# The first loads of a two-stream decoder trunk: the second stream's x, the constants and retention's tables are issued later

**Profile.** The page is one execution under the profiler, slowest core; times in us unless marked ns, Lnnn a source line. Parts: engine busy times, 40 slices in busy tenths (PEclk is TensorE's granted clock), DMA queues, the critical chain, the costliest instruction groups (busy, mean ns, idle before and its releaser), DMA issues.

```text
span 3545.7 us, 54546 instructions; the slowest of 8 cores (3535.3 to 3545.7 us)
## 1 busy us (share of the span) xinstructions
PE 3130.7 (88%) x19104; PEld 1470.1 (41%) x19104; DVE 1459.3 (41%) x2637; ACT 1076.9 (30%) x1829; POOL 708.9 (20%) x916
## 2 busy tenths in 40 slices
PE   5999789778999987799989998888799999768996
PEld 2444334334444443344444443333344444323443
DVE  2217444543141158731231275445411521877213
ACT  1114332342131147421231143334311311673112
POOL 1012122220120124400210222223102102233011
PEclk9999898779999998899999998888899999988998
DMA  7442344544434423334464424444344344231441
GB/s 154 72 72 49 115 98 90 131 106 72 72 54 78 72 40 58 62 50 74 92 155 72 78 42 133 128 123 116 71 72 72 60 72 66 47 58 33 73 72 55
DMA packets 106955, 284.59 MB, mean 80 GB/s; under 512 B 16320, under 2 KB 16960, under 8 KB 106432
## 3 DMA queue, kind: packets, MB, share of 16 engines
q0 software_dynamic: 53280, 191.13, 32.0%
q1 hardware_dynamic: 53408, 89.98, 7.7%
HBM read 427.51 MB, written 44.65 MB: 133 GB/s over the span
## 4 chain that ended last, share of the span: by engine, by line
PE 80%; DVE 5%; issue 5%; DMA 4%; ACT 4%; SPq 0%; POOL 0%; DVEq 0%; ACTq 0%; POOLq 0%
PE ps L716 80%; DMA s_regC<-sret 2%; DVE s_xa L751 2%; DMA s_xa<-xT 1%; ACT s_regC L745 1%; ACT s_fp L745 1%; DMA ret_s<-s_regC 1%; ACT s_xb L745 1%; DVE s_regC L756 1%; ACT L745 1%; PE ps L726 1%; ACT s_regB L745 1%; DVE s_fp L1551 0%; SPq L156 0%; DVE s_regB L756 0%
## 5 line engine op out<-in xcount | busy, mean ns | idle before, releaser
L716 PE MATMUL ps<-s_xb,s_wb 128*128 128x512 bf16 (+1 forms) x10944 | 1739.3, 317 | 166.0 <-ACT s_xb L745 90.4
L716 PEld LDWEIGHTS ps<-s_xb,s_wb 128*128 128x128 bf16 x10944 | 820.1, 98 | 1072.8 <-issue 243.8
L156 POOL DMA_DIRECT2D s_wb<-wts x370 | 202.9, 548 | 1974.6 <-PE ps L716 1820.8
L745 ACT ACTIVATE s_sa<-ps 128x512 bf16<-128x512 f32 (+2 forms) x376 | 219.0, 583 | 1005.7 <-PE ps L716 1005.5
L716 PE MATMUL ps<-s_regB,s_wb 128*128 128x32 bf16 (+1 forms) x3856 | 510.0, 283 | 7.8 <-ACT s_fp L745 4.6
L716 PE MATMUL ps<-s_regA,s_wb 128*128 128x512 bf16 x1928 | 448.9, 381 | 44.0 <-DVE s_regA L751 38.9
L716 PEld LDWEIGHTS ps<-s_regB,s_wb 128*128 128x128 bf16 x3856 | 251.4, 98 | 270.1 <-issue 38.5
L751 DVE TENSOR_TENSOR s_regB<-ps,s_sa 128x512 bf16<-128x512 f32 (+2 forms) x200 | 131.4, 657 | 547.5 <-PE ps L716 526.9
L751 DVE TENSOR_TENSOR s_regA<-ps,s_sa 128x512 bf16<-128x512 f32 x176 | 121.7, 692 | 456.4 <-PE ps L716 449.1
L745 ACT ACTIVATE s_zq<-s_xa 128x512 bf16<-128x512 f32 x192 | 121.1, 631 | 591.8 <-DVE s_xa L756 478.0
L716 PEld LDWEIGHTS ps<-s_regA,s_wb 128*128 128x128 bf16 x1928 | 180.9, 98 | 250.4 <-issue 53.3
(11 more groups left out here) (115 smaller groups left out, 2139.6 us busy)
## 6 DMA issues: line engine op xcount, KB each, us to landing
s_wb<-wts POOLq DMA_DIRECT2D x354, 512.0 KB, 5.3
s_regC<-sret SPq DMA_DIRECT2D x128, 256.0 KB, 3.8
ret_s<-s_regC SPq DMA_DIRECT2D x128, 256.0 KB, 2.5
s_xa<-xT SPq DMA_DIRECT2D x32, 256.0 KB, 9.6
yT<-s_regA SPq DMA_DIRECT2D x16, 256.0 KB, 3.8
yT<-s_regB SPq DMA_DIRECT2D x16, 256.0 KB, 2.2
s_wb<-wts POOLq DMA_DIRECT2D x8, 416.0 KB, 5.0
s_regC<-rot SPq DMA_DIRECT2D x2, 1056.0 KB, 22.8
```

The source lines that it names most:

```text
L156: self.prog[eng].append(("o", lambda e, o=out, i=in_: e.dma_start(out=o, in_=i), d.h, 16))
L716: ins = e.matmul(out, l, r, start=(start and i == 0), stop=(stop and i == n - 1))
L745: return e.activation(out=out, in_=in_, func=func, **kw)
```

**Starting point.**

| What | Value |
|---|---|
| median of 3 runs | 3546.13 us (3545.93 to 3552.31) |
| the profiled execution | 3547.24 us, span 3545.7 us on its slowest core |
| spans of the 8 cores | 3535.3 to 3545.7 us |
| PE (matmul) busy | 3130.7 us, 88% of the span |
| DVE, ACT, POOL busy | 41%, 30%, 20% of the span |
| DMA | 80 GB/s over the span; q0 (weights) 32.0%, q1 7.7% of 16 engines' span |
| mean granted TensorE clock of the slowest core | 0.925 |

**Task.**

```python
def swiglu(x, w_in, w_out):
    g, u = jnp.split(x @ w_in, 2, axis=-1)
    return (jax.nn.silu(g) * u) @ w_out

# first operation of layer 0, then retention
x = layer_norm(ALPHA * x + 0.5 * swiglu(x, ffn1_w_in[layer], ffn1_w_out[layer]),
               ln_g[layer, 0], ln_b[layer, 0])
m, s = retention_mixer(x, pos, ret_states[j], ret_w_in[j], ret_gn_g[j], ret_w_out[j])
x = layer_norm(ALPHA * x + m, ln_g[layer, 1], ln_b[layer, 1])
```

**Change tried.** The constants' loads (`ptab`, `ctab`) and everything else in `init` are emitted after the first stream's seventh cast (`xb0[6]`) was emitted. The second stream's loads of x and the sample columns' load, in the first group alone, are emitted after the first `ffn_evac`, and wait on the chip for its product, which VectorE writes. The buffers of `regC`, which `pre()` sets up for retention and for RG-LRU in each group, get the write of product 12 of the first stream as one more wait; retention's tables (`rot`) and states are loaded into them.

```diff
         def init():
+            yield ths[0].xb0[6]
             yield Dma("sync", ptab_t[:], ptab_d[:, :], ptab_b, True, 100)
             yield Dma("sync", ctab_t[:], ctab_d[:, :], ctab_b, True, 500)
             yield mset("dve", ones_t[:], 1.0 / D, (ones_b,))
...
+        gate = {"ev": Ev()}
+
         def loadx(th, g, kc, exb, exa):
             ci, c0 = th.ci, th.c0
             xs = xa_t[:, kc, c0:c0 + CN]
             o = xcols(g, ci)
+            if g == 0 and ci == 1:
+                yield gate["ev"]
+                xa_b[ci][kc].r["gate"] = gate["tok"]
             yield Dma("sync", xs, xT_d[:, kc, o:o + CN], xa_b[ci][kc], True, 256)
...
         def loadxS(g, exb, exa):
             xs = xa_t[:, :, PG:T]
             o = xcols(g, 2)
+            if g == 0:
+                yield gate["ev"]
+                xa_b[2].r["gate"] = gate["tok"]
             yield Dma("sync", xs, xT_d[:, :, o:o + SCOL], xa_b[2], True, 128)
...
         def ffn_evac(th, j, ig, iu, h, hb, ev):
...
             ev.on = True
+            if not gate["ev"].on:
+                gate["tok"] = hb.w
+                gate["ev"].on = True
...
             if pre is not None:
+                regC.legacy[("e", "dve")] = hb[12].w
                 pre()
```

**Forecast.** The first half-step is bound by TensorE in steady state, 7.31 us per pair of items, and starved before. Start losses fall from 41.3 to about 24.5 us, a gain near 17 us, giving 3529 us, range 3520 to 3539.

**After the run.** New time over old: 0.9959, so close to no change.

The changed kernel took 3537.88 us as the median of 12 runs beside 3550.97 us for the kernel before. Both medians hold some runs that were disturbed on one die, so the comparison goes by the undisturbed ones: the ratio is 0.9959, 95% interval 0.9948 to 0.9971, which is 14.6 us faster (10.3 to 18.5 us of 3551 us).

A forecast was written before the change was run, and what follows sets the result against it.

The forecast's parts named there:

- The wait is filled: TensorE's start: six to eight first-stream items, about 3.5 us each, go ahead of the second stream, filling its 16.05 us wait.
- Weights at about 3.1 us per item: Weight loads at the start: 3.1 us per 512 KB item, just under TensorE's 3.5 us, so weights come in time.
- The first matmul hardly moves: TensorE's start stays near 19.5 us: constants leave the queue (2 to 3 us), but 3.84 us of clears probably precede the eighth cast.
- The second stream's x lands near 45 us: Second stream's load at the start: its 2.1 MB take 8 us more and land near 45 us, when TensorE comes to it.
- 2 to 4 us are lost to late weights or x: TensorE's start: a remaining loss of 2 to 4 us to late weights or x, beside about 2 us to item 0's slow clock.
- About 17 us in all: Whole gain at TensorE's start: about 24.5 us lost instead of 41.3, a gain near 17 us.
- The tables of retention cost nothing: Retention's tables, now behind product 12, are needed much later and cost nothing.
- The other way: Strongest rival: changed order shifts later stages' stream interleaving, giving back all the gain and more, to about 3555 us; slower: 0.03.

**Why the prediction was right.**

The main cause: TensorE no longer stands still for the second stream's x, because eight items of the first stream precede it. An item is 16 matmuls of 512 columns on one buffer of weights. Before, TensorE waited 15.8 us (mean of 8 cores) for that x after one item, and 1.8 us more for the sample columns; after the change one wait of 0.9 us is left. The order alone is enough: with every load left where it was and only the second stream's matmuls and casts placed behind items of the first stream, the kernel took 0.9943 of the time before (0.9923 to 0.9963), and GpSimd issued the 21st weight load 18.2 us earlier, against 17.2 us in the changed kernel (means of 8 cores, one execution each).

Point by point:

- *The wait is filled because the builder puts six to eight items of the first stream first.* Right: eight. They ran as 128 matmuls in 30.36 us on the profiled core, without one wait.
- *Weights at about 3.1 us per item keep up with TensorE's 3.5 us.* Right in outcome: no wait for weights in the changed kernel, and only 1.6 us of them (mean of 8 cores) when x, tables and states were left beside the weights in the queues. The margin was thinner than forecast: the reading that gave 3.1 us gives 3.5 us in the changed kernel (4.38 MB in 48.3% of 60 us on the profiled core).
- *The first matmul hardly moves, because the clears eat what the constants give.* Right in kind, mis-sized: 19.5 us was forecast, and it came at 21.3 us in the mean, 2.0 us later than before. The sixth cast of the first stream's x came earlier (14.28 us on core 3, where the kernel before had it at 15.92 us), and then the clears of the states, 4.06 us on GpSimd, stood before the eighth. With the clears put behind that cast the first matmul came at 17.6 us (one execution).
- *The second stream's x lands near 45 us, when TensorE comes to it.* Right: GpSimd's last cast of it began at 46.97 us on the profiled core, and TensorE was done with the eight items at 51.9 us.
- *2 to 4 us are lost to late weights or x.* Too much, and of another kind: 0.9 us, on every core, because ScalarE's last casts of x stood behind its operation on the first stream's eighth item. That this made good the late first matmul is luck: two errors of about 2 us cancel in the sum.
- *About 17 us in all.* The 21st weight load was issued 17.2 us earlier in the mean; this is called the lead. The sum nearly closes: TensorE's waits fell from 36.9 us (19.3 + 15.8 + 1.8) to 22.2 us (21.3 + 0.9), which is 14.7 us; 2.0 us more come from the second stream's first 16 matmuls, which took 5.6 us in the mean right after the long wait, where 16 in a running stretch take 3.6 us. That makes 16.7 us.
- *The tables of retention cost nothing behind product 12.* No harm was seen: on the profiled core they were issued from 105.82 us on, and ScalarE's first operation on their buffers came at 173.07 us, still 18.8 us earlier than on that core before (191.88 us).
- *The other way, that the order of later stages changes and gives the gain back.* It did not arise on TensorE: behind the first items its matmuls come in the same order in both kernels.

The time: 3529 us was forecast, 17 us less than before. By the ratio the gain is 14.6 us (10.3 to 18.5), so the size was right within what the measurement tells. The absolute time, 3535.8 us as the median of the runs compared, is 7 us over the forecast, 5 us of them because the three runs known before lay that much under the median of the fuller set. Whether the 2.6 us between the lead and the gain are lost later or are the spread of the runs stays open. The leads of single cores drift both ways after the first 300 us: by the last weight load the mean lead fell to 8.5 us in the changed kernel's profiled execution, the slowest of the runs compared, but rose from 18.2 to 20.7 us with the order alone and from 21.9 to 26.6 us with all parts of the change and the clears behind the eighth cast (one execution each). So nothing ties the fall to the change, though no run isolated its cause.

The 2.0 us are the clock. The two stretches of 16 matmuls in the kernel before on core 3, 19 to 25 us and 41 to 48 us, the first 13 of the second stretch by themselves, and the running stretch of the changed kernel on the same core (busy times with counts, granted clock, DMA share, GB/s):

```profile
19.00:25.00 6.00, 5.40 (x16) 1.90 (x16) 2.15 (x4) 3.12 (x4) 2.53 (x5) 1.00 1.05 214
41.00:48.00 7.00, 6.32 (x16) 2.17 (x16) 0.43 (x1) 0.00 (x0) 0.00 (x0) 0.60 1.04 239
41.00:46.50 5.50, 5.44 (x13) 1.96 (x14) 0.43 (x1) 0.00 (x0) 0.00 (x0) 0.50 1.04 226
```

```profile
27.00:52.00 25.00, 24.89 (x116) 11.04 (x114) 6.57 (x15) 10.20 (x17) 2.45 (x4) 1.00 0.77 169
```

After 16.63 us of idling 16 matmuls took 6.32 us, the first 13 of them 5.44 us (0.42 us each) at a granted clock of 0.50, the 1.2 GHz level; in the running stretch 116 took 24.89 us (0.21 us each) at 1.00, the 2.4 GHz level. For the first stretch of all the column reads 1.00 although its 16 matmuls took 5.40 us, so it does not show the cause there; that stretch is about as long in both kernels (5.7 and 5.8 us in the mean) and cancels. The kernel before came out of idling twice, the changed one once.

The Trainium skill, "TensorE: Matmul & The Clock Gate", section "The mechanism", says that matmuls start and end strictly in program order, while weight loads may be pulled ahead. This case agrees: in the kernel before TensorE idled 16.63 us on core 3 before the second stream's first matmul, although the first stream's next item stood behind it, and with the order alone changed such an item started at 25.14 us (on core 5).

**What to carry to other kernels.**

Where engines run a fixed order, look at the longest wait at the start and ask what other work had its inputs by then; putting that work first can be worth more than making the late load faster. Here the order alone gave the whole lead of 18 us, and moving the constants, the clears and retention's tables added nothing to it (with only the second stream's x and the sample columns held back the lead was 18.8 us, with all parts 17.2 us), though without the new order these moves shorten the same wait and gave 8.6 us. The last 0.9 us are the same thing on another engine: casts that stand behind work that comes later than their data. When init code is moved behind an event of the builder, look at where its slow pieces land in each engine's queue: the clears, done long before the casts when they ran at 2 us, held the first matmul back by 3.7 us when they ran at 16 us (mean of 8 cores, by the one execution with the clears behind the eighth cast).

**What the hardware showed beside this.**

VectorE's scaling of a 128x512 f32 tile takes 0.43 us, but took 4.03 us in the changed kernel beside GpSimd's clears, on the profiled core 3:

```profile
15.02 0.43 DVE L765 TENSOR_SCALAR s_xa<-s_xa 128x512 f32<-128x512 f32 x1 [0.58 <-POOL s_xb L772]
...
15.64 4.03 DVE L765 TENSOR_SCALAR s_xa<-s_xa 128x512 f32<-128x512 f32 x1
16.07 4.06 POOL L775 MEMSET s_s<- 128x512 f32 x8
```

With the clears put behind the eighth cast, on core 6, one such operation took 3.91 us beside them, and a GpSimd cast that ran beside another such operation took 1.96 us, where casts take 0.61 us elsewhere. The Trainium skill, "SBUF — State Buffer", section "Who interferes with whom", says that VectorE in a two-port mode, which this kind of operation can enter, and GpSimd exclude each other through a shared pair of ports, and that whoever issues first has the pair for its whole instruction. The first half agrees with the 4.03 us. The second does not by the profile's starts: the VectorE operation began 0.43 us before the clears and still took about as long as all of them. Whether a reported start is that of the issue, no run here shows.
